# Feed-forward's first projection: weights as the stationary operand, no turns of h

**Trace summary.** The page is one execution under the profiler, slowest core; times in us unless marked ns, Lnnn a source line. Parts: engine busy times, 40 slices in busy tenths (PEclk is TensorE's granted clock), DMA queues, the critical chain, the costliest instruction groups (busy, mean ns, idle before and its releaser), DMA issues.

```text
span 2011.8 us, 26376 instructions
## 1 busy us (share of the span) xinstructions
PE 1993.3 (99%) x9796; PEld 1647.4 (82%) x9796; DVE 1222.3 (61%) x1438; ACT 1027.0 (51%) x1318; POOL 282.6 (14%) x365
## 2 busy tenths in 40 slices
PE   8999999999999999999999999999999999999998
PEld 7888887788888888887788888888888888788886
DVE  5555799865546555798855556556565555545554
ACT  5444676754444444686654436454554445455443
POOL 1000469200000000468200002111100000000000
PEclk9999999999999999999999999999999999999999
DMA  7554454455554554554445544443435554415552
GB/s 268 200 187 175 173 204 160 176 188 188 188 188 186 184 188 183 181 196 165 178 176 197 186 183 168 148 148 144 147 126 209 188 188 168 176 66 200 187 187 94
DMA packets 54627, 354.16 MB, mean 176 GB/s; under 512 B 7696, under 2 KB 8336, under 8 KB 12816
## 3 DMA queue, kind: packets, MB, share of 16 engines
q1 hardware_dynamic: 53968, 352.51, 48.5%
q10 hardware_dynamic: 576, 0.53, 0.1%
HBM read 351.97 MB, written 1.05 MB: 175 GB/s over the span
## 4 chain that ended last, share of the span: by engine, by line
PE 89%; DVE 6%; ACT 2%; DVEq 1%; issue 1%; DMA 0%; SPq 0%; POOLq 0%; ACTq 0%; POOL 0%
PE psum L1953 63%; PE psum L2010 18%; DVE wlo L1104 3%; PE psum L2088 1%; PE psum L2025 1%; DVE psum L1331 1%; PE psum L2425 1%; PE psum L2446 1%; PE psum L1965 1%; PE psum L2432 1%; ACT whi L587 1%; DVEq L1323 1%; PE psum L2136 0%; DMA raw<-w_stream 0%; PE psum L2165 0%
## 5 line engine op out<-in xcount | busy, mean ns | idle before, releaser
L1104 DVE TENSOR_TENSOR wlo<-raw,whi 128x2048 fp32r<-128x2048 f32 x325 | 751.5, 2315 | 388.8 <-ACT whi L587 386.4
L1953 PE MATMUL psum<-whi,xTh 128*128 128x512 f32 (+1 forms) x1920 | 763.2, 398 | 5.1 <-DVE xTl L1121 3.9
L1953 PE MATMUL psum<-whi,xTl 128*128 128x512 f32 (+1 forms) x1920 | 745.0, 388 | 0.0
L1953 PE MATMUL psum<-wlo,xTh 128*128 128x512 f32 (+1 forms) x1920 | 744.6, 388 | 0.0
L587 ACT ACTIVATE whi<-raw 128x2048 fp32r<-128x2048 f32 x325 | 622.0, 1916 | 238.3 <-PE psum L2010 151.6
L1953 PEld LDWEIGHTS psum<-whi,xTh 128*128 128x128 f32 x1920 | 360.7, 188 | 81.8 <-issue 6.3
L1953 PEld LDWEIGHTS psum<-whi,xTl 128*128 128x128 f32 x1920 | 360.5, 188 | 75.6
L1953 PEld LDWEIGHTS psum<-wlo,xTh 128*128 128x128 f32 x1920 | 361.2, 188 | 68.0
L2010 PE MATMUL psum<-whi,braT 128*128 128x512 f32 x1056 | 337.8, 390 | 0.0
L2010 PEld LDWEIGHTS psum<-whi,braT 128*128 128x128 f32 x1056 | 198.2, 188 | 41.2
L2010 PE MATMUL psum<-wlo,braT 128*128 128x512 f32 x528 | 205.5, 389 | 0.0
(11 more groups left out here) (258 smaller groups left out, 1460.5 us busy)
## 6 DMA issues: line engine op xcount, KB each, us to landing
raw<-w_stream SPq DMA_DIRECT2D x326, 1024.0 KB, 4.8
bias<-chunks SPq DMA_DIRECT2D x18, 256.0 KB, 5.0
x<-x_in SPq DMA_DIRECT2D x2, 512.0 KB, 5.3
raw<-w_stream SPq DMA_DIRECT2D x4, 256.0 KB, 7.6
arena<-gate_w SPq DMA_DIRECT2D x2, 512.0 KB, 5.0
arena<-fins SPq DMA_DIRECT2D x2, 512.0 KB, 5.5
con<-consts SPq DMA_DIRECT2D x1, 720.0 KB, 11.1
out<-x ACTq DMA_DIRECT2D x2, 256.0 KB, 2.3
```

Of the source, the lines that this page charges most:

```text
L1104: TT(wlo[:, r], raw[:, r], whi[:, r].bitcast(F32), ALU.subtract).then_inc(lo_done, 1)
L1953: ins = pe.matmul(dst(rb), s(kt)[:, rows], w[:, r, at_:at_ + cols], start=start and n == 0 and k == 0, stop=stop and n == len(kts) - 1 and ...
```

**Timings so far.**

| | before |
|---|---|
| time, median of 3 | 2015.71 us |
| profiled execution: time, span | 2013.65 us, 2011.8 us |
| TensorE matmuls, busy | 1993.3 us (99%), 9796 of them |
| TensorE weight loads, busy | 1647.4 us (82%), 9796 of them |
| VectorE, ScalarE, GpSimd busy | 1222.3, 1027.0, 282.6 us |
| chain that ended last | PE 89%, DVE 6%, ACT 2% |
| lines 1953 and 2010 in that chain | 63% and 18% |
| mean granted TensorE clock | 0.999 |

**Computes.**

```python
def rms_norm(x, g):
    xf = x.astype(jnp.float32)
    y = xf * lax.rsqrt(jnp.mean(xf * xf, axis=-1, keepdims=True) + NORM_EPS)
    return (y * g.astype(jnp.float32)).astype(x.dtype)

def swiglu(x, w1, w2):
    gu = x @ w1
    g, u = gu[..., :D_FF], gu[..., D_FF:]
    return (jax.nn.silu(g) * u) @ w2

...
        x = x + 0.5 * swiglu(rms_norm(x, ffn1_norm[l]), ffn1_w1[l], ffn1_w2[l])
```

**Change tried.** The first projection now holds a 128 x 128 weight tile still and moves the 256 tokens: for each tile three matmuls (`whi` by `xh`, `wlo` by `xh`, `whi` by `xl`) into the same 256 columns. Gate and up come out with hidden columns in the partitions and tokens in the columns, two tiles of each in one PSUM bank, so h isn't turned any more. In the second slot of a unit the order is tile of output first, so the gate bank is complete half-way.

The row scale now differs by column. It goes to DRAM and back, spread over all partitions (`rs_row`); VectorE multiplies the gate by it ahead of Silu. The up half isn't scaled; its scale is put into the residual (`rs_out`, made on GpSimd).

```diff
...
 NORM_TURNS = [(f"norm{b}", "split") for b in range(4)]
-FFN_TURNS = NORM_TURNS + [(f"h{j}.{rb}", "split") for j in range(UNITS) for rb in range(RB)]
+FFN_TURNS = NORM_TURNS
 MIX_TURNS = (NORM_TURNS + [("glu0", "act"), ("glu1", "act"), ("val0", "dve"), ("val1", "dve"), ("lx0", "act"), ("lx1", "act"),
...
-        xTh, xTl = sb("xTh", [P, KT, S], F32R), sb("xTl", [P, KT, S], F32R)
+        xT = sb("xT", [P, KT, 2, S], F32R)
+        xTh, xTl = xT[:, :, 0], xT[:, :, 1]
         latT = sb("latT", [P, 2, 5, S], F32R)
...
         junk = arena[:, o_junk:o_junk + D]
-        f_sg, f_h = region(o_mla, RB, 256), region(o_mla + 512, RB, 256)
+        f_g, f_u = region(o_mla, 2, S), region(o_mla + 512, 2, S)
         gfin = arena[:, o_g:o_g + D]
...
-        def gate_up(b, j):
-            if isinstance(j, int) and j == 0:
-                return pair(0)
-            return psum[:, 4:6]
+        def up_bank(j):
+            return 0 if isinstance(j, int) and j == 0 else 4
+        def up_half(j, part):
+            return psum[:, up_bank(j) + part].rearrange("p (t s) -> p t s", s=S)
...
                 split(b, 0)
+                act.wait_ge(r_done, b.norm + 1)
+                act.dma_start(rs_dram.rearrange("(p r) -> p r", r=RB), rs).then_inc(rs_stored, 16)
                 split(b, 1)
+                act.wait_ge(rs_stored, b.ffn * 16 + 16)
+                act.dma_start(rs_row[:], rs_dram.partition_broadcast(P)).then_inc(rs_row_in, 16)
                 def silu(j):
-                    unit_products(act, b, j)
-                    for rb in range(RB):
-                        act.activation(f_sg[:, rb], gate_up(b, j)[:, rb, 0:256], ACT.Silu, scale=rs[:, rb:rb + 1]).then_inc(silu_done, 1)
+                    act.wait_ge(gate_scaled, b.ffn * UNITS + j + 1)
+                    act.activation(f_g, f_g, ACT.Silu).then_inc(silu_done, 1)
                 def h_hi(j):
-                    for rb in range(RB):
-                        act.wait_ge(turned, b.turn + j * 2 + (5 + rb))
-                        act.activation(h_of(b, j, 0)[:, :, rb * P:(rb + 1) * P], psum[:, 6 + rb, 0:256].rearrange("p (t s) -> p t s", s=P),
-                                       ACT.Copy).then_inc(thi, 1)
+                    act.wait_ge(h_done, b.ffn * UNITS + j + 1)
+                    act.activation(h_of(b, j, 0), f_u, ACT.Copy).then_inc(h_hi_done, 1)
...
-                act.wait_ge(r_done, b.norm + 1)
                 silu(0)
...
                 unit(UNITS - 1, ahead=2)
+                h_hi(UNITS - 1)
                 if not b.final:
                     split(b, 3 * UNITS - 2)
-                h_hi(UNITS - 1)
                 if b.next and b.next.by_residue:
...
                     xs = x[:, rb, c * W:(c + 1) * W]
-                    STT(xs, pair(u0 + c)[:, rb], scale, xs, ALU.mult, ALU.add).then_inc(x_done, 1)
+                    by = scale if isinstance(scale, float) else scale[:, rb:rb + 1]
+                    STT(xs, pair(u0 + c)[:, rb], by, xs, ALU.mult, ALU.add).then_inc(x_done, 1)
...
-                def h_rows(j):
-                    for rb in range(RB):
-                        dve.wait_ge(silu_done, b.ffn * (2 * UNITS) + j * 2 + (rb + 1))
-                        ins = STT(f_h[:, rb], gate_up(b, j)[:, rb, 256:512], rs[:, rb:rb + 1], f_sg[:, rb], ALU.mult, ALU.mult)
-                    ins.then_inc(h_row, 1)
+                def gate(j):
+                    if isinstance(j, int) and j == 0:
+                        dve.wait_ge(rs_row_in, b.ffn * 16 + 16)
+                    dve.wait_ge(gate_in, b.ffn * UNITS + j + 1)
+                    src, dst = (ap.rearrange("p t (r c) -> p t r c", r=RB) for ap in (up_half(j, 0), f_g))
+                    by = rs_row[:].rearrange("p (c r) -> p r c", r=RB).unsqueeze(1).to_broadcast([P, 2, RB, P])
+                    TT(dst, src, by, ALU.mult).then_inc(gate_scaled, 1)
+                def h(j):
+                    unit_products(dve, b, j)
+                    dve.wait_ge(silu_done, b.ffn * UNITS + j + 1)
+                    TT(f_u, up_half(j, 1), f_g, ALU.mult).then_inc(h_done, 1)
                 def h_lo(j):
-                    for rb in range(RB):
-                        dve.wait_ge(thi, b.thi + j * 2 + (5 + rb))
-                        rows = slice(rb * P, (rb + 1) * P)
-                        TT(h_of(b, j, 1)[:, :, rows], psum[:, 6 + rb, 0:256].rearrange("p (t s) -> p t s", s=P),
-                           h_of(b, j, 0)[:, :, rows].bitcast(F32), ALU.subtract).then_inc(tdve, 1)
+                    dve.wait_ge(h_hi_done, b.ffn * UNITS + j + 1)
+                    TT(h_of(b, j, 1), f_u, h_of(b, j, 0).bitcast(F32), ALU.subtract).then_inc(h_lo_done, 1)
...
                     split(b, 0, more=j * 3)
-                    h_rows(j)
+                    gate(j)
+                    h(j)
                     if ahead == 3:
...
-                h_rows(0)
+                gate(0)
+                h(0)
                 with dve.Fori(1, UNITS - 1) as j:
...
                 pool.drain()
+                TS(rs_out, rs, b.ffn_scale, None, ALU.mult)
                 TS(rs8, rs, HD ** -0.5, None, ALU.mult).then_inc(r_done, 1)
...
-                def up(i, half, ready=never, more=0, j=1):
-                    ins = use(b, i, [(4 * half + k, k * W) for k in range(4)], W, xh, xl, ready, lambda rb: gate_up(b, j)[:, rb],
-                              half == 0, half == 1, more=more)
+                def up(i, half, j, ready=never, more=0):
+                    r, start = ring(b, i), isinstance(j, int) and j == 0
+                    first = start and half == 0 and not b.early
+                    if not (start or half or (isinstance(j, int) and j == 1)):
+                        pe.wait_ge(h_done, b.ffn * UNITS + j)
+                    if not first:
+                        pe.wait_ge(lo_done, b.slot + more + (i + 1))
+                    if half and not start:
+                        order = [(k, m) for m in range(4) for k in range(4)]
+                    elif start and half == 0 and b.early:
+                        order = [(k, m) for ms in ((0, 1), (2, 3)) for k in range(2) for m in ms] + [(k, m) for k in (2, 3) for m in range(4)]
+                    else:
+                        order = [(k, m) for k in range(4) for m in range(4)]
+                    seen = set()
+                    for k, m in order:
+                        kt = 4 * half + k
+                        if k not in seen:
+                            seen.add(k)
+                            if first and k < 3:
+                                pe.wait_ge(piece_lo, k + 1)
+                            elif first:
+                                pe.wait_ge(lo_done, 1)
+                            ready(kt)
+                        dst, at_ = up_half(j, m // 2)[:, m % 2], k * W + m * P
+                        for n, (w, tokens) in enumerate(((whi, xh(kt)), (wlo, xh(kt)), (whi, xl(kt)))):
+                            ins = pe.matmul(dst, w[:, r, at_:at_ + P], tokens, start=kt == 0 and n == 0 and m % 2 == 0, stop=kt == KT - 1 and n == 2 and m % 2 == 1)
+                        if (kt, m) == (KT - 1, 1):
+                            ins.then_inc(gate_in, 1)
                     ins.then_inc(slot_used, 1)
...
-                    pe.wait_ge(tdve, b.tdve + j * 2 + 6)
+                    pe.wait_ge(h_lo_done, b.ffn * UNITS + j + 1)
                     pe.wait_ge(lo_done, b.slot + more + (i + 1))
...
-                def turn_h(j):
-                    for rb in range(RB):
-                        pe.wait_ge(tdve, b.tdve + j * 2 + (3 + rb))
-                        for t in range(2):
-                            ins = pe.transpose(psum[:, 6 + rb, t * P:(t + 1) * P], f_h[:, rb, t * P:(t + 1) * P], ident)
-                        ins.then_inc(turned, 1)
                 def unit(j, first=False):
-                    if not first:
-                        pe.wait_ge(h_row, b.ffn * UNITS + j)
-                    up(-1, 0, more=j * 3)
-                    if first:
-                        pe.wait_ge(h_row, b.ffn * UNITS + j)
-                    turn_h(j - 1)
-                    up(0, 1, more=j * 3)
+                    up(-1, 0, j, more=j * 3)
+                    up(0, 1, j, more=j * 3)
                     down(1, j - 1, more=j * 3, first=first)
...
                     j = UNITS - 1
-                    pe.wait_ge(h_row, b.ffn * UNITS + j)
-                    up(3 * j - 1, 0)
-                    turn_h(j - 1)
-                    up(3 * j, 1)
+                    up(3 * j - 1, 0, j)
+                    up(3 * j, 1, j)
                     before, last = 3 * j + 1, 3 * j + 2
...
                         down_block(before, j - 1, 1, 0)
-                        pe.wait_ge(h_row, b.ffn * UNITS + UNITS)
-                        turn_h(j)
                         down_block(before, j - 1, 0, 1)
...
                     down_block(before, j - 1, 0, 1)
-                    pe.wait_ge(h_row, b.ffn * UNITS + UNITS)
```

(25 more changed lines are left out.)

**Estimate beforehand.** The prediction took TensorE to bound the kernel: 29 us off for the turns, 15 + 7 us on for halved moves and their loads, about 7 us faster, 2008 us, range 1990 to 2030.

**Outcome.** Slower: a run takes 0.86% more time than it did.

The changed kernel takes 2032.32 us (median of 4 runs, 2031.44 to 2034.37) against 2015.37 us for the kernel before in the same comparison: a ratio of 1.0086, with a 95% interval of 1.007 to 1.0102. That is 17 us more.

What follows compares the result with a forecast made beforehand.

Steps and rivals of the forecast that it cites:

- What bounds the kernel: Whole kernel: TensorE bounds it, busy 99% of the span; VectorE (61%) and ScalarE (51%) have room.
- The turns at 0.43 us a unit, 29 us: Four turns of h in each of 66 units, all on the path: removing them saves 29 us.
- Two halves therefore cost 2.1% more than one whole: First projection: two 256-column moves replace one of 512, 0.0047 us more each, 15 us over 3,168.
- 15 + 7: First projection, us added: 15 for halving 3,168 moves, 7 for full loads under the 256-column moves.
- A full load fits under a 256-column move, but only by 0.006 us: First projection: a 128-column load hides under each short move; 0.001 us per move added, 6 to 8 us.
- The scales' trip through DRAM not charged: Row scales' way through DRAM: two slots of weights, some 11 us, to finish, so it costs nothing.
- The other side named in the prediction: First projection: load and move don't overlap cleanly, 0.1204 us a move, 44 us gained, about 2030 us; slower by over 0.2%: 0.32.

**Why the prediction was wrong.**

The change came out slower because one 512-column matmul, 0.227 us from the next, became two of 256 columns that stand 0.120 us apart: 0.013 us more for each of 3,168 pairs, 41 us by the trace. The old kernel with nothing changed but these halves took 2054.3 us, 39.5 us more than before. This outweighs the 29 us that the turns had cost; the trip of the row scales through DRAM added 5 to 7 us more.

- **What bounds the kernel: right.** TensorE's stream of matmuls set the end before and after, and the four runs that changed that stream or a wait in it all showed in the time. The granted clock was 0.999 in both profiles, so it has no part in this.
- **The turns at 0.43 us a unit, 29 us: right.** The 66 groups of turns in the trace before, priced like that, come to 29.2 us. From the old kernel with halved moves to the changed kernel with its scales not sent through DRAM, which differ in the turns, the operand held and the work on h that goes with them, the time fell from 2054.3 to 2025.04 us, 29.3 us.
- **"Two halves therefore cost 2.1% more than one whole": this step failed.** It measured 5.7% (0.240 for 0.227 us), so the term was 41 us and not 15 + 7. The price was taken from 256-column moves with loads of 16 columns, 0.1174 us apart, and set against 512-column moves of a stretch in which those stood 0.230 us apart instead of 0.227. Against 0.227 us the same two halves (0.2348 us) would have come to 25 us. The other 16 us are the 0.0026 us by which a matmul that holds 128 columns stands further from the next (0.120 us); the prediction had added 0.001 us for that. With 3,696 of the 6,336 matmuls cut to 16 held columns, load and product both, the kernel took 2016.38 us, 16 us less.
- **"A full load fits under a 256-column move, but only by 0.006 us": nothing here contradicts that it fits, but it was no reason to add little.** In that run the starts stood 0.113 us apart with a full load under the 256-column move of a matmul that held 16, and a matmul that held 128 columns still took 0.120 us with a load of 16 under it. So the 0.120 us was not the longer of move and load. The move has its share: with 3,696 moves cut from 256 to 240 columns and the loads kept, the time fell by 25.5 us to 2006.78 us. What makes up the rest was not found.
- **The scales' trip through DRAM not charged: wrong, 5 to 7 us.** I gave it two slots of weights, some 11 us, to finish. That VectorE and ScalarE are busy only 61% and 51% says nothing of when their work is due. The trip took 9.8 us to land in the first block (21.59 to 31.35 us), but it begins only after squares, the root and a split on ScalarE, and behind it come gate, silu, product, the splitting of a slot of weights (2.29 us on VectorE) and the high and low parts of h. TensorE stood about 1.1 us there in that block. With the scales left out of DRAM the kernel took 2025.04 us instead of 2032.32, and the wait was gone.
- **The other side named in the prediction is what happened,** nearly to the number: it gave 0.1204 us a move and about 2030 us, and the trace shows 0.1200 us. That 2030 lies so near 2032 is in part luck: its 44 us for the halves were 41, and the trip that it left out made up for that and more. Its reason, that a half keeps the whole's 0.0137 us above its columns at 2.4 GHz, gives the right size (0.1200 - 0.1067 = 0.0133 us), but the part is not the same for every matmul: it was 5 ns less, on average, for those that held only 16 columns.

The Trainium skill, "TensorE: Matmul & The Clock Gate", section "LDWEIGHTS (loading the stationary operand)", puts a load at its columns / 1.2 ns, an estimate of 107 ns for 128; the 0.111 us between matmuls of 160 columns lie about 4% above it. The same page, section "Back-to-back issue gap", gives an isolated matmul N / 2.4 + 2.5 ns, an estimate of 109 ns for 256 columns, and warns that in a stream of load and matmul pairs both set the distance. By that formula two halves would cost hardly more than one whole; the trace has 120 and 227 ns, and the measurement decides. The warning agrees with the move (0.343 instead of 0.360 us for three matmuls, two of them with 240 columns); that the load has its share is not shown, since the run that cut it narrowed the product too.

**What to carry to other kernels.**

Price a matmul by the distance of starts in a stream with the same move and the same load; a row that matches only one of the two can be too low (here 0.1174 for 0.120 us), and a few ns matter when they are multiplied by thousands. Swapping the operands to save transposes pays only if the moves stay long: here 48 split moves cost 0.62 us a unit (48 x 0.013) and the turns only 0.43 us. A scale that changes from per-partition to per-column needs a way across partitions; start that trip early (here it took 9.8 us), or put the factor where rows are still rows, as the change does with the up half.

**What the runs showed of the hardware that was not expected.**

Two matmuls with the same move need not stand the same distance apart. Per matmul with float32 rounded operands, at granted clocks of 0.998 and 0.999: 0.120 us with 256 columns moved and 128 held, about 0.115 us on average with 16 held (0.360 less 0.010 us for two of three), about 0.1115 us with 240 moved and 128 held (0.343 us less 0.120, halved), and the same 0.111 us with 160 moved. So from 240 down to 160 columns next to nothing was gained, and between 240 and 256 a column cost more than elsewhere (8.5 ns for 16 columns, where the step from 256 to 512 columns costs 6.7 ns for 16).

By the starts, the load that runs under a move is not what makes it 0.120 us: behind a matmul that held 128 columns it stayed 0.120 us with a load of 16 columns under it, and behind one that held 16 it was 0.113 us with a load of 128 under it. Those with 16 held had both a smaller load of their own and a smaller product; which of the two shortened the distance wasn't tried apart.
